# Gate product inside the first unit, decay matrices made together, log-sigmoid on ScalarE and the queries moved ahead of the convolution inputs in a one-layer mLSTM and Conformer step

## Chip, cores and metric

One Trainium2 chip, all 8 cores in one program. The metric is the device time of one execution in microseconds (us), of the slowest core. No core talks to another: core c computes the c-th block of 64 prompt frames and the c-th of 8 running streams, and rebuilds what it needs of the frames before its own.

## The reference, cut to what matters

```python
hin = rmsnorm(x, g_pre_mix)
z = hin @ w_in                               # q, k, v, o, i/f gates, conv a/b, gm, gc
it = z_i + b_i
lf = log_sigmoid(z_f + b_f)                  # 4 heads
b = cumsum(lf);  a = b + m0
dmat = where(causal, b_t - b_s + it_s, -inf)
m = max(a, max_s dmat)
w_state = exp(a - m);  w_intra = exp(dmat - m)
p = w_intra * (q @ k.T)
num = p @ v + w_state * (C0 @ q)
den = sum(p) + w_state * (n0 @ q)
h = num / max(|den|, exp(-m))                # then a norm over the head, times sigmoid(o)
...
u = z_ca * sigmoid(z_cb)
cv = silu(layernorm(depthwise_conv31(cache + u)))
merged = sigmoid(gm) * (h @ w_branch_m) + sigmoid(gc) * (cv @ w_branch_c)
x = x + rmsnorm(merged @ w_out)
x = x + rmsnorm(square(relu(rmsnorm(x) @ w_ff1)) @ w_ff2)
```

D_MODEL is 1024, there are 4 heads of 256, the kernel is 31 taps wide, D_FF is 4096, everything in float32. `w_intra` is called the decay matrix here; a core has one of 80x80 for each head (64 prompt frames and 16 of its stream).

## The kernel before, in words

The weights are streamed once. They lie in 38 units of two tiles each (`UNITS`), a tile is 128x2048 float32 or 1 MB, and tiles are numbered in that order, so unit u uses tiles 2u and 2u+1. A ring of 7 tiles (RAW) is filled by DMA from SyncE's queue: the load of tile n waits until tile n-7 has been multiplied (`tile_done`). ScalarE copies each tile to a rounded part HI (line 529, `hi`, a ring of 4: it waits for tile n-4 to be done), VectorE subtracts it to make the rest LO (line 740, `lo`, written over RAW), and TensorE makes each product from three matmuls of 512 columns, high by high, low by high, high by low (line 1078). 24 matmuls are one unit for 80 own frames, 12 a half (one tile).

Units of one kind belong together. "kv" is keys and values of a head, which needs five passes (slots) over its two tiles, for the frames of three chunks of 128, a rest, and the own frames. "q", "o", "gm" and "gc" are queries, output gates and merge gates for 512 columns, "cab" is a quarter of the convolution input and its gate. "wc", "wm", "wo", "f1" and "f2" are the later projections.

All other work hangs on slots in two tables written by hand: `PRE[slot]` is done before a slot's own evacuation (on TensorE: between its two halves, by `between`), `TAGS[slot]` after it. Each engine walks both lists in order, so these tables are the order of every engine's queue, and a wait at the front of a queue holds all that stands behind it. The parts that matter here:

- `ifs` (lines 617 and 880) splits the weights of the i/f gates into high and low. `gates` is their product on TensorE (from line 1233), its copy out of PSUM by ScalarE in 8 pieces (line 630), and the rows made of it on VectorE (`gates_rows`, lines 772 to 787); rows are 4 heads by 544 frames in WK.
- `log1` to `log4` are log-sigmoid, cumulative sum and running maxima (lines 795 to 827), with three ScalarE instructions (Exp, Ln, Exp) in `log1`. The last instruction, line 827, signals `own_rows`. `exps` on ScalarE then makes the exponentials, and `cols` on TensorE turns them into columns (line 1258), of which `scale` makes weighted values.
- For each head: `state` (TensorE), `score` (QK and the exponent of the decay on TensorE, the Exp with a table load on ScalarE into WT, the product pT on VectorE), `read` (TensorE, then ST on ScalarE with `colo` as scale, then a chain of small VectorE instructions that ends in line 955), `update`, `carry`, `turn`. `turn` on TensorE waits for line 955.
- `tu` turns a convolution input; `tq` turns queries. `lnback` is the Silu of the convolution branch on ScalarE (line 586); its last copies CVH and CVL are the input of the "wc" units.
- `busy` at the start runs matmuls on zeros until the first weights are there.

Of the kernel before, what the change touches and what calls it, by code (L numbers as in the profile page):

```python
# [26 lines left out]
P = 128  # L27
# [19 lines left out]
PC = 3  # L47
# [15 lines left out]
UNITS = [("kv", 0), ("cab", 0), ("cab", 1), ("q", 0), ("cab", 2), ("o", 0), ("cab", 3), ("gm", 0), ("q", 1), ("kv", 1),  # L63
# [33 lines left out]
PRE[slot("kv", 0, 3)] += [(x_, 3) for x_ in ("hi", "lo")]  # L97
TAGS[slot("kv", 0, 3)] += [("sums", 0), ("sum", 0), ("sum", 1), ("sum", 2), ("ifs", 0)]
TAGS[slot("kv", 0, 4)] += [("sums", 1)]
for part_, s_ in (("gates", slot("cab", 0)), ("log1", slot("cab", 1)), ("log2", slot("q", 0)), ("log3", slot("cab", 2)),  # L100
                  ("log4", slot("o", 0))):
    PRE[s_] += [(part_, 0)]
PRE[slot("cab", 3)] += [("exps", 0)]
TAGS[slot("cab", 3)] += [("cols", 0), ("scale", 0)]
# [13 lines left out]
PRE[slot("gc", 1)] += [("read", HEADS - 1)]  # L118
# [32 lines left out]


# [19 lines left out]
def build(nc):  # L172
# [106 lines left out]

    KV, KVO, vwso = sb("KV", [CL, PC + 1, DH + DE]), sb("KVO", [OWN, DH + DE]), sb("vwso", [OWN, DE])  # L280
# [130 lines left out]
    with nc.Block() as block:  # L411
# [115 lines left out]
        def _(act):  # L527
# [78 lines left out]
            def parts(todo):  # L606
                for part, h in todo:
# [28 lines left out]
                    if part == "log1":  # L636
                        act.wait_ge(sem("r_abs"), 1)
                        f(row(3), row(3), "r_exp", ACT.Exp)
                        act.wait_ge(sem("r_exp"), 1)
                        f(row(4), row(3), "r_ln", ACT.Ln, bias=1.0)  # L640
                        act.wait_ge(sem("r_ln"), 1)
                        f(row(5), row(4), "r_inv", ACT.Exp, scale=-1.0)
                    if part == "exps":
# [12 lines left out]
                    if part == "score":
                        act.wait_ge(sem("t_s"), h + 1)
                        wait(act, "pT", h)
                        f(WT[:, :], B7[0:OWN, P:P + OWN], "wt", ACT.Exp, bias=colo[:, G_, h:h + 1])
                    if part == "read":  # L660
                        act.wait_ge(sem("t_st"), h + 1)
                        wait(act, "nd", h)
                        f(ST1[:, :], B6[0:OWN, 0:DE], "st1", ACT.Identity, scale=colo[:, WST, h:h + 1])
# [68 lines left out]
        def _(dve):  # L732
# [38 lines left out]
            def gates_rows():  # L771
# [97 lines left out]
            def parts(todo):  # L869
                for part, h in todo:  # L870
# [59 lines left out]
                    if part == "score":  # L930
                        dve.wait_ge(sem("wt"), h + 1)
# [518 lines left out]
```

## Time and profile before

| what | value |
|---|---|
| median of 3 runs | 401.69 us (401.19 to 404.41) |
| the profiled execution, its own time | 400.53 us |
| its span (slowest core, core 7) | 398.9 us |
| spans of the 8 cores | 394.3 to 398.9 us |
| TensorE, VectorE, ScalarE, GpSimd busy | 92%, 75%, 64%, 4% of the span |
| mean granted TensorE clock, core 7 | 0.971 |
| HBM read | 84.62 MB |

Times in rows are from the start of core 7's span. A row of a timeline is start, duration, engine, line, operation, output<-input with its shape and count; a bracket at its end is the idle time of the engine just before it and the instruction that ended it.

### The profile page before, as it was taken

How to read it: one execution, taken by the hardware profiler on the slowest of the kernel's cores; microseconds unless marked ns; L12 is line 12 of the kernel's file. 1: busy time of each engine (PE TensorE's matmuls, PEld its weight loads, DVE VectorE, ACT ScalarE, POOL GpSimd, SP SyncE). 2: the span in 40 equal slices, each digit the busy share in tenths (PEclk: the TensorE clock that was granted, in tenths of full speed). 3: DMA queues.
4: the chain of work that ended last, by engine and by line, in shares of the span. 5: the costliest groups of instructions: out<-in, count | busy, mean ns of one | idle time of the engine just before them, and what ended most of it. 6: DMA issues, size and time to landing. Idle time of an engine off the chain costs nothing.

```text
span 398.9 us, 5318 instructions; the slowest of 8 cores (394.3 to 398.9 us)
## 1 busy us (share of the span) xinstructions
PE 368.9 (92%) x1650; PEld 256.1 (64%) x1650; DVE 299.7 (75%) x318; ACT 255.2 (64%) x362; POOL 14.9 (4%) x19
## 2 busy tenths in 40 slices
PE   7789799877999999999999999789899999999893
PEld 5567587545767777777777676446576666666562
DVE  2897838999745996299718982698967998896782
ACT  2566539847654845888549259946657887775660
POOL 0140100000000000000000000000002000000000
PEclk9999799989899999999999999969999999999998
DMA  6999737968562029301998069949995999999961
GB/s 122 334 319 317 253 107 223 322 219 320 194 214 91 0 47 307 126 0 35 95 64 302 4 193 301 349 156 305 315 355 196 317 318 343 337 339 343 332 241 33
DMA packets 18331, 87.65 MB, mean 220 GB/s; under 512 B 4972, under 2 KB 5484, under 8 KB 8960
## 3 DMA queue, kind: packets, MB, share of 16 engines
q1 hardware_dynamic: 18304, 87.31, 72.7%
q8 instruction: 14, 0.23, 0.2%
q14 instruction: 13, 0.11, 0.1%
HBM read 84.62 MB, written 2.68 MB: 219 GB/s over the span
## 4 chain that ended last, share of the span: by engine, by line
PE 64%; DVE 13%; issue 8%; DMA 6%; ACT 5%; SPq 2%; DVEq 1%; POOL 1%; POOLq 0%; ACTq 0%
PE g L1078 52%; PE pair L1078 10%; DVE LO L740 5%; DMA RAW<-wts 3%; DMA WK<-xo 3%; PE t L1082 2%; ACT L529 1%; SPq L423 1%; DVE SS L760 1%; DVE WK L408 1%; SPq L427 1%; ACT HI L529 1%; DVE CV L973 1%; ACT WK L529 1%; ACT WK L586 1%
## 5 line engine op out<-in xcount | busy, mean ns | idle before, releaser
L740 DVE TENSOR_TENSOR LO<-RAW,HI 128x2048 fp32r<-128x2048 f32 (+2 forms) x82 | 172.4, 2127 | 10.8 <-ACT HI L529 9.4
L529 ACT ACTIVATE HI<-RAW 128x2048 fp32r<-128x2048 f32 (+2 forms) x82 | 146.0, 1787 | 39.7 <-DMA RAW<-wts 19.7
L1078 PE MATMUL g<-HI,XOH 128*80 128x512 f32 (+2 forms) x128 | 53.7, 419 | 5.0 <-DVE LO L740 5.0
L1078 PE MATMUL g<-LO,XOH 128*80 128x512 f32 (+2 forms) x128 | 52.7, 412 | 0.0
L1078 PE MATMUL g<-HI,XOL 128*80 128x512 f32 (+2 forms) x128 | 52.6, 411 | 0.0
L1078 PE MATMUL g<-HI,XPH 128*128 128x512 f32 x96 | 39.4, 411 | 4.8 <-DVE LO L740 3.1
L1078 PE MATMUL g<-LO,XPH 128*128 128x512 f32 x96 | 37.9, 395 | 0.0
L1078 PE MATMUL g<-HI,XPL 128*128 128x512 f32 x96 | 37.9, 394 | 0.0
L626 ACT ACTIVATE WK<-U,cst_sb 128x64 f32<-128x64 f32 x124 | 31.0, 406 | 0.8 <-DVE CV L973 0.8
L1078 PEld LDWEIGHTS g<-HI,XOH 128*80 128x80 f32 (+2 forms) x128 | 22.1, 173 | 14.2 <-issue 6.7
L1078 PEld LDWEIGHTS g<-LO,XOH 128*80 128x80 f32 (+2 forms) x128 | 22.0, 172 | 9.3 <-issue 0.7
L1078 PEld LDWEIGHTS g<-HI,XOL 128*80 128x80 f32 (+2 forms) x128 | 22.1, 173 | 8.6 <-issue 1.1
L1078 PE MATMUL g<-HI,FH 128*80 128x512 f32 x64 | 25.4, 397 | 1.1 <-DVE LO L740 1.1
L1078 PEld LDWEIGHTS g<-HI,XPH 128*128 128x128 f32 x96 | 18.1, 188 | 12.1 <-issue 8.3
L1078 PE MATMUL g<-HI,HFH 128*80 128x512 f32 x64 | 25.3, 396 | 0.4 <-DVE HFL L994 0.4
L1078 PE MATMUL g<-HI,FL 128*80 128x512 f32 x64 | 25.2, 394 | 0.0
L1078 PE MATMUL g<-HI,HFL 128*80 128x512 f32 x64 | 25.1, 391 | 0.0
L1078 PE MATMUL g<-LO,HFH 128*80 128x512 f32 x64 | 25.0, 391 | 0.0
L1078 PE MATMUL g<-LO,FH 128*80 128x512 f32 x64 | 24.9, 390 | 0.0
L973 DVE TENSOR_REDUCE CV<-WK 128x80 f32<-128x2480 f32 x8 | 21.9, 2736 | 0.8
L1078 PEld LDWEIGHTS g<-LO,XPH 128*128 128x128 f32 x96 | 18.1, 188 | 4.2
L1078 PEld LDWEIGHTS g<-HI,XPL 128*128 128x128 f32 x96 | 18.1, 189 | 3.6
(229 smaller groups left out, 522.0 us busy)
## 6 DMA issues: line engine op xcount, KB each, us to landing
RAW<-wts SPq DMA_DIRECT2D x72, 1024.0 KB, 8.7
RAW<-wts SPq DMA_DIRECT2D x6, 512.0 KB, 12.1
CTD<-ctd SPq DMA_DIRECT2D x1, 1028.0 KB, 25.9
ctp_o<-CTP SPq DMA_DIRECT2D x4, 257.0 KB
ctd_o<-CTD SPq DMA_DIRECT2D x4, 257.0 KB
WK<-xp SPq DMA_DIRECT2D x4, 256.0 KB, 8.9
RAW<-wts SPq DMA_DIRECT2D x4, 256.0 KB, 7.7
WK<-xo SPq DMA_DIRECT2D x1, 632.0 KB, 11.7
```

The lines of the kernel that those rows point to most:

```text
L408: return e.tensor_tensor(prod[k % 2][:, o:o + n, :], win, cw[:, k, :].unsqueeze(1).to_broadcast([P, n, CONV_W]), ALU.mult)
L423: sp.dma_start(RAW[:, n % R, a:b], wts[n, :, a:b]).then_inc(sem(loaded(n, x)), 16)
L427: sp.dma_start(raw_p[:, c, ks], xp_in[:, c, ks]).then_inc(sem(f"xp_in{c}_{x}"), 16)
L529: act.activation(o, i, fn, **kw).then_inc(sem(name), 1)
L586: ins = act.activation(CVS[:, 4 * x + k, :], four((part, h, x))[:, k, :], ACT.Silu, scale=vec("ln_g", 4 * x + k, 1), bias=vec("ln_b", 4 * ...
L626: ins = act.activation(prod[1][:, 0:LP, w], U[:, h, w:w + LP], ACT.Copy, scale=cw[:, h, w:w + 1])
L740: tt(LO[:, s, c], RAW[:, s, c], HI[:, n % HR, c].bitcast(F32), ALU.subtract).then_inc(sem("w_lo"), 1)
L760: dve.tensor_reduce(SS[:, o], x.rearrange("p k t -> p t k"), AX.X, ALU.add).then_inc(sem("ss"), 1)
L973: dve.tensor_reduce(CV[:, h, :], prod[h % 2], AX.X, ALU.add).then_inc(sem("cv"), 1)
L1078: return pe.matmul(o, w, x, start=start, stop=stop)
L1082: return pe.transpose(o, i, ident[0:n, 0:n])
```

## The change

It does these things:

1. `UNITS` puts the first queries ("q", 0) right behind ("kv", 0), and all four "cab" units behind it. The order of the units is kv0, q0, cab0, cab1, cab2, cab3, o0, gm0, q1 instead of kv0, cab0, cab1, q0, cab2, o0, cab3, gm0, q1. From q1 on it is as before.
2. The product of the gates is a part of its own, `if_product`, between the halves of the last slot of kv0; its weights are split one slot earlier. `gates` (the 5 small matmuls and VectorE's rows) is between the halves of q0.
3. Log-sigmoid: ScalarE makes Abs, Exp, Relu of the negative, Ln, Exp plus 1, and the inverse (six instructions of 4x544 in `log1`, now behind q0); VectorE keeps three in `log1` and one less in `log2`.
4. `exps` is behind cab3. `cols` and a new part `decays` are between the halves of o0: TensorE makes the exponents of all four heads' decays and ScalarE takes their Exp, three into a new place WT3 over CTP and one into WT. `score` keeps QK and the product.
5. ST of `read` is made by VectorE (from PSUM) instead of ScalarE. For the last head, all engines do `read` before the HI and LO of tile 33 instead of behind them.
6. `busy` at the start runs 16 matmuls instead of 10.

```diff
-UNITS = [("kv", 0), ("cab", 0), ("cab", 1), ("q", 0), ("cab", 2), ("o", 0), ("cab", 3), ("gm", 0), ("q", 1), ("kv", 1),
+UNITS = [("kv", 0), ("q", 0), ("cab", 0), ("cab", 1), ("cab", 2), ("cab", 3), ("o", 0), ("gm", 0), ("q", 1), ("kv", 1),
...
+PRE[slot("kv", 0, 4)] += [("if_product", 0)]
+TAGS[slot("q", 0)] += [("log1", 0)]
...
-TAGS[slot("cab", 3)] += [("cols", 0), ("scale", 0)]
+TAGS[slot("cab", 3)] += [("exps", 0)]
+PRE[slot("o", 0)] += [("cols", 0), ("decays", 0)]
+TAGS[slot("o", 0)] += [("scale", 0)]
...
+PRE[slot("gc", 1)].insert(0, ("read", HEADS - 1))
...
                     if part == "log1":
+                        act.wait_ge(sem("r_if"), 1)
+                        x_f = WK[32:32 + HEADS, 0:NG]
+                        f(row(3), x_f, "r_abs", ACT.Abs)
                         act.wait_ge(sem("r_abs"), 1)
-                        f(row(3), row(3), "r_exp", ACT.Exp)
+                        f(row(3), row(3), "r_exp", ACT.Exp, scale=-1.0)
+                        f(row(2), x_f, "r_neg", ACT.Relu, scale=-1.0)
                         act.wait_ge(sem("r_exp"), 1)
                         f(row(4), row(3), "r_ln", ACT.Ln, bias=1.0)
+                        f(row(6), row(3), "r_one", ACT.Identity, bias=1.0)
                         act.wait_ge(sem("r_ln"), 1)
                         f(row(5), row(4), "r_inv", ACT.Exp, scale=-1.0)
...
+                    if part == "decays":
+                        act.wait_ge(sem("t_decay"), 1)
+                        act.wait_ge(sem("cols"), 1)
+                        for h_ in range(HEADS):
+                            f(decay(h_), B7[0:OWN, h_ * OWN:(h_ + 1) * OWN], "wt", ACT.Exp, bias=colo[:, G_, h_:h_ + 1])
...
-                V.link(dve.tensor_copy(row(1), WK[32:32 + HEADS, 0:NG]))
-                V.link(ts(row(2), row(1), 0.0, None, ALU.min))
-                stt(row(3), row(2), 2.0, row(1), ALU.mult, ALU.subtract).then_inc(sem("r_abs"), 1)
+                dve.sem_inc(sem("r_if"), 1)
...
-                dve.wait_ge(sem("r_exp"), 1)
-                V.link(ts(row(6), row(3), 1.0, None, ALU.add))
-                V.link(ts(row(6), row(6), -1.0, None, ALU.add))
-                V.link(tt(row(6), row(3), row(6), ALU.subtract))
+                dve.wait_ge(sem("r_one"), 1)
+                V.link(stt(row(6), row(6), -1.0, row(3), ALU.add, ALU.subtract))
                 dve.wait_ge(sem("r_inv"), 1)
-                V.link(tt(row(6), row(6), row(5), ALU.mult))
+                V.inc(tt(row(6), row(6), row(5), ALU.mult))
+                dve.wait_ge(sem("r_neg"), 1)
+                V.link(stt(row(2), row(2), -1.0, row(4), ALU.mult, ALU.subtract))
...
-                        dve.wait_ge(sem("st1"), h + 1)
...
+                        V.link(ts(ST1[:, :], B6[0:OWN, 0:DE], colo[:, WST, h:h + 1], None, ALU.mult))
...
+                        for h_ in range(HEADS):
+                            o = slice(h_ * OWN, (h_ + 1) * OWN)
+                            mm(B7[0:OWN, o], hot(h_, OWN), own[:, 3, :], True, False)
+                            ins = mm(B7[0:OWN, o], ident[0:OWN, 0:OWN], mask, False, True)
+                        ins.then_inc(sem("t_decay"), 1)
...
-            busy(B7, 10)
+            busy(B7, 16)
```

**Place one, `log1`.** On VectorE before, from the bias of the gates' rows (L784) to the second convolution input UT (L1039); WK are the rows, LO the low parts of weight tiles:

```order
L784 TENSOR_SCALAR WK<-WK,cst_sb 36x544
L785 COPY WK<-WK 4x544
L786 TENSOR_SCALAR WK<-WK 4x544
L787 SCALAR_TENSOR_TENSOR WK<-WK 4x544
L1039 SCALAR_TENSOR_TENSOR UT<-g,rsc,SB 110x256
L740 TENSOR_TENSOR LO<-RAW,HI 128x2048 x2
L795 TENSOR_SCALAR WK<-WK 4x544
L796 TENSOR_SCALAR WK<-WK 4x544
L797 TENSOR_TENSOR WK<-WK 4x544
L799 TENSOR_TENSOR WK<-WK 4x544
L1039 SCALAR_TENSOR_TENSOR UT<-g,rsc,SB 110x256
```

The same place on VectorE in the changed kernel, where the LO are those of tiles 6, 7 and 8:

```order
L797 TENSOR_SCALAR WK<-WK,cst_sb 36x544
L753 TENSOR_TENSOR LO<-RAW,HI 128x2048
L806 SCALAR_TENSOR_TENSOR WK<-WK 4x544
L808 TENSOR_TENSOR WK<-WK 4x544
L810 SCALAR_TENSOR_TENSOR WK<-WK 4x544
L753 TENSOR_TENSOR LO<-RAW,HI 128x2048
L1049 SCALAR_TENSOR_TENSOR UT<-g,rsc,SB 110x256
L753 TENSOR_TENSOR LO<-RAW,HI 128x2048
```

Seven instructions of four partitions became three, and one LO instead of two and a UT stands between the bias and them.

On ScalarE in the changed kernel, from the evacuation of kv0's own frames (KVO) to the first gate of a convolution input (SB); the six WK are `log1`, the HI behind them those of tiles 7 and 8:

```order
L711 ACTIVATE KVO<-g,rsc 80x512
L538 ACTIVATE HI<-RAW 128x2048 x2
L719 ACTIVATE QT<-g,rsc 80x512
L538 ACTIVATE WK<-WK 4x544 x6
L538 ACTIVATE HI<-RAW 128x2048 x2
L538 ACTIVATE SB<-g,rsc 110x256
```

Before, three WK stood between the HI of tile 7 and that of tile 8; now six stand ahead of both, and the first SB is behind those.

**Place two, `cols`.** On TensorE in the changed kernel, between the halves of o0 (tiles 12 and 13): the columns of the exponentials (own, WK, mix), then the exponents of the four decays (cst_sb holds the identity and the mask):

```order
L1092 MATMUL pair<-cst_sb,own 80x4 x4
L1092 MATMUL pair<-cst_sb,WK 128x4 x3
L1092 MATMUL pair<-cst_sb,mix 128x4
L1088 MATMUL pair<-own,cst_sb 128x2 x4
L1088 MATMUL pair<-own,cst_sb 80x80
L1088 MATMUL pair<-cst_sb 80x80
```

The last two rows stand there four times, once a head. Before, the first four rows stood behind both halves of cab3 (tiles 12 and 13), and each head's two decay matmuls in its own score.

**Place three, the last read.** On VectorE before, in gc1: pT of the last head, the low parts of tile 32, of the convolution branch (CVL), of tile 33, and then the read (ND and BN_STATS are its first two):

```order
L933 TENSOR_TENSOR pT<-WT,pair 80x80
L740 TENSOR_TENSOR LO<-RAW,HI 128x2048
L860 TENSOR_TENSOR CVL<-WK,CVH 128x320 x2
L740 TENSOR_TENSOR LO<-RAW,HI 128x2048
L940 TENSOR_TENSOR ND<-ST_64,pair 80x257
L942 BN_STATS sm<-ND 80x6
```

The same in the changed kernel:

```order
L943 TENSOR_TENSOR pT<-WT,pair 80x80
L753 TENSOR_TENSOR LO<-RAW,HI 128x2048
L870 TENSOR_TENSOR CVL<-WK,CVH 128x320 x2
L949 TENSOR_SCALAR ST_65<-pair,colo 80x257
L950 TENSOR_TENSOR ND<-ST_65,pair 80x257
L952 BN_STATS sm<-ND 80x6
```

The read with its new first instruction stands ahead of the low part of tile 33, which comes behind the read's last instruction.

## Rows read from the trace of the kernel before

**Rows 1.** Stretches of core 7: length, busy time (count) by engine, clock, DMA share.

```profile
core 7: us, PE busy (x) PEld busy (x) DVE busy (x) ACT busy (x) POOL busy (x), PEclk, DMA share, GB/s
...
46.00:50.00 4.00, 4.00 (x11) 2.88 (x10) 2.46 (x7) 0.00 (x0) 1.01 (x1) 0.50 0.54 211
...
99.00:103.00 4.00, 4.00 (x12) 2.46 (x12) 1.41 (x6) 3.96 (x4) 0.00 (x0) 0.57 0.70 252
111.00:227.00 116.00, 116.00 (x514) 84.49 (x513) 81.26 (x93) 74.61 (x177) 1.63 (x3) 1.00 0.53 107
262.00:269.00 7.00, 7.00 (x22) 4.24 (x21) 6.63 (x6) 1.92 (x1) 0.00 (x0) 0.67 0.18 69
...
310.00:373.00 63.00, 63.00 (x297) 41.11 (x296) 55.84 (x40) 46.58 (x38) 0.00 (x0) 1.00 1.00 333
```

**Rows 2.** Timeline of TensorE in the gate stage, where it had waited.

```profile
44.35 1.19 PE L1078 MATMUL pair<-ones,SS 128*128 128x1 f32 x8 [2.77 <-DVE SS L760]
...
82.00 0.43 PE L1078 MATMUL g<-HI,XOH 128*80 128x512 f32 x1 [2.29 <-DVE LO L740]
...
97.75 0.29 PE L1082 MATMUL pair<-cst_sb,own 4*80 4x4 f32 x4 [1.62 <-ACT own L529]
```

**Rows 3.** Timeline of VectorE, 58 to 76 us.

```profile
58.06 0.72 DVE L774 TENSOR_TENSOR WK<-WK 36x544 f32<-36x544 f32 x1 [6.51 <-ACT WK L529]
...
60.70 0.43 DVE L785 COPY WK<-WK 4x544 f32<-4x544 f32 x1
...
67.57 0.42 DVE L795 TENSOR_SCALAR WK<-WK 4x544 f32<-4x544 f32 x1
...
75.64 0.70 DVE L802 TENSOR_TENSOR WK<-WK 4x544 f32<-4x544 f32 x1
```

**Rows 4.** The chain that ended last: start, length, engine, line.

```profile
50.93 6.45 PE pair L1078 x58
...
106.80 4.39 PE pair L1078 x24
...
119.22 5.58 PE g L1078 x24
```

**Rows 5.** Timeline of ScalarE, 56 to 98 us.

```profile
56.37 1.60 ACT L529 ACTIVATE WK<-pair 36x80 f32<-36x80 f32 x8 [11.36 <-PE pair L1078]
...
62.74 1.28 ACT L529 ACT_TABLE_LOAD   x1
64.03 2.16 ACT L529 ACTIVATE WK<-WK 4x544 f32<-4x544 f32 x3
...
95.15 1.28 ACT L529 ACT_TABLE_LOAD   x1 [2.53 <-DVE own L827]
```

**Rows 6.** Timeline of TensorE: the exponent of one head's decay.

```profile
110.53 0.36 PE L1078 MATMUL pair<-own,cst_sb 4*80 4x80 f32 x2
110.82 0.37 PE L1078 MATMUL pair<-cst_sb 80*80 80x80 f32 x2
```

**Rows 7.** Timeline of TensorE around the start of wc1.

```profile
259.07 0.33 PE L1082 MATMUL t<-cst_sb,ND 80*128 80x80 f32 x2 [1.74 <-DVE ND L955]
261.16 0.69 PE L1078 MATMUL g<-HI,CVH 128*80 128x512 f32 x1 [1.76 <-DVE LO L740]
```

**Rows 8.** Timeline of ScalarE, 243 to 252 us.

```profile
243.76 1.28 ACT L529 ACT_TABLE_LOAD   x1
...
249.85 1.95 ACT L529 ACTIVATE HI<-RAW 128x2048 fp32r<-128x2048 f32 x1
```

**Rows 9.** Timeline of VectorE, 251 to 259 us.

```profile
251.90 2.29 DVE L740 TENSOR_TENSOR LO<-RAW,HI 128x2048 fp32r<-128x2048 f32 x1 [1.27 <-ACT HI L529]
254.11 0.41 DVE L940 TENSOR_TENSOR ND<-ST,pair 80x257 f32<-80x257 f32 x1
...
258.73 4.48 DVE L740 TENSOR_TENSOR LO<-RAW,HI 128x2048 fp32r<-128x2048 f32 x2
```

**Rows 10.** A stretch of core 3, columns as in the first group, TensorE alone.

```profile
260.00:280.00 20.00, 17.32 (x78) 1.00 0.81 264
```

More of the change, by code:

```diff
@@ L96 @@
 TAGS[slot("kv", 0, 2)] += [("sum", PC + 1)]
-PRE[slot("kv", 0, 3)] += [(x_, 3) for x_ in ("hi", "lo")]
-TAGS[slot("kv", 0, 3)] += [("sums", 0), ("sum", 0), ("sum", 1), ("sum", 2), ("ifs", 0)]
+PRE[slot("kv", 0, 3)] += [("ifs", 0)] + [(x_, 3) for x_ in ("hi", "lo")]
+TAGS[slot("kv", 0, 3)] += [("sums", 0), ("sum", 0), ("sum", 1), ("sum", 2)]
+PRE[slot("kv", 0, 4)] += [("if_product", 0)]
 TAGS[slot("kv", 0, 4)] += [("sums", 1)]
-for part_, s_ in (("gates", slot("cab", 0)), ("log1", slot("cab", 1)), ("log2", slot("q", 0)), ("log3", slot("cab", 2)),
-                  ("log4", slot("o", 0))):
+TAGS[slot("q", 0)] += [("log1", 0)]
+for part_, s_ in (("gates", slot("q", 0)), ("log2", slot("cab", 1)), ("log3", slot("cab", 2)), ("log4", slot("cab", 3))):
     PRE[s_] += [(part_, 0)]
-PRE[slot("cab", 3)] += [("exps", 0)]
-TAGS[slot("cab", 3)] += [("cols", 0), ("scale", 0)]
+TAGS[slot("cab", 3)] += [("exps", 0)]
+PRE[slot("o", 0)] += [("cols", 0), ("decays", 0)]
+TAGS[slot("o", 0)] += [("scale", 0)]
 for j_ in range(4):
@@ L117 @@
 TAGS[slot("gc", 0)] += [("score", HEADS - 1)]
-PRE[slot("gc", 1)] += [("read", HEADS - 1)]
 TAGS[slot("wc", 0)] += [("turn", HEADS - 1)]
@@ L278, in build @@
     rows = over("rows_sb", [W_N], F32, at_ctp, 0, HEADS)
+    WT3 = over("WT3", [HEADS - 1, OWN], F32, at_ctp, (HEADS - 1) * 2 * DE + 2, OWN)
+    assert W_N <= (HEADS - 1) * 2 * DE and (HEADS - 1) * OWN + 2 <= 2 * DE
     KV, KVO, vwso = sb("KV", [CL, PC + 1, DH + DE]), sb("KVO", [OWN, DH + DE]), sb("vwso", [OWN, DE])
@@ L302, in wait, with decay @@
             e.wait_ge(sem(name), v)
+    def decay(h):
+        return WT3[:, h, :] if h < HEADS - 1 else WT[:, :]
     class Chain:
@@ L627, in parts @@
                         ins.then_inc(sem("prod"), 1)
-                    if part == "gates":
+                    if part == "if_product":
                         act.wait_ge(sem("t_gates"), 1)
-                        act.wait_ge(sem("ss"), PC + 2)
+                        act.wait_ge(sem("ss"), 1)
                         ext, rem = OWN + PC * CL, OWN + PC * CL + EXT
@@ L652, in parts @@
                         f(own[:, 6, :], own[:, 2, :], "w_exp", ACT.Exp, scale=-1.0)
+                    if part == "decays":
[3 more added lines that the diff above has]
+                            f(decay(h_), B7[0:OWN, h_ * OWN:(h_ + 1) * OWN], "wt", ACT.Exp, bias=colo[:, G_, h_:h_ + 1])
                     if part == "state":
                         act.wait_ge(sem("t_ct"), h + 1)
+                        if h == HEADS - 1:
+                            act.wait_ge(sem("pT"), h)
                         f(CTP[:, h, :, :], PB45[:, :, 0:DE], "ct")
[L656 to L663, printed above, removed]
             act.wait_ge(sem("g_set"), 1)
@@ L792, in log_rows1 @@
             def log_rows1():
-                dve.wait_ge(sem("r_exp"), 1)
-                V.link(ts(row(6), row(3), 1.0, None, ALU.add))
-                V.link(ts(row(6), row(6), -1.0, None, ALU.add))
-                V.link(tt(row(6), row(3), row(6), ALU.subtract))
+                dve.wait_ge(sem("r_one"), 1)
+                V.link(stt(row(6), row(6), -1.0, row(3), ALU.add, ALU.subtract))
                 dve.wait_ge(sem("r_inv"), 1)
-                V.link(tt(row(6), row(6), row(5), ALU.mult))
+                V.inc(tt(row(6), row(6), row(5), ALU.mult))
+                dve.wait_ge(sem("r_neg"), 1)
+                V.link(stt(row(2), row(2), -1.0, row(4), ALU.mult, ALU.subtract))
             def log_rows2():
-                V.link(tt(row(6), row(6), row(4), ALU.add))
-                V.link(tt(row(2), row(2), row(6), ALU.subtract))
+                V.link(tt(row(2), row(2), row(6), ALU.add))
                 V.link(tt(row(2)[:, ps], row(2)[:, ps], rows[:, W_VALID:W_VALID + NPRIOR], ALU.mult))
@@ L1232, in parts @@
                         frame_sums(cols, "t_ss")
-                    if part == "gates":
+                    if part == "if_product":
                         pe.wait_ge(sem("ifl"), 1)
@@ L1249, in parts @@
                         ins.then_inc(sem("t_gates"), 1)
+                    if part == "gates":
                         pe.wait_ge(sem("rs"), 2)
```

10 lines of the change are left out of this document (5 added, 5 removed).

## The prediction

> **What bounds the kernel now.** I read the waits of TensorE first, then a table of stretches, then the timelines of the engines that it waits for. TensorE is busy 92% of the span, so there are few places to gain. From 111 to 227 us it has work all the time at the full clock, and again from 310 to 373 us, where the DMA engines are full too [rows 1]. Before 111 us lies the gate stage, and there TensorE waits: 2.77 us for the sums of squares, 2.29 for a low part of a weight tile, 1.62 for the exponentials [rows 2], with two shorter waits of the same kind as the second between. After such waits the granted clock was at its lower level (1.2 GHz): 0.50 from 46 to 50 us, 0.57 from 99 to 103 [rows 1]. A half unit of 12 matmuls takes 2.8 us at the full clock (half of 5.58, [rows 4]). The lower one after `cols` cost 0.43 of 4.0 us, 1.7 us.
>
> What does TensorE wait for? VectorE. It stands still 6.51 us before the gates' rows [rows 3], since ScalarE's copy waited 11.36 us for the gates' product [rows 5]; from 58.06 us to the last row instruction (the one that lets ScalarE go at 95.15, [rows 5]) it never stops: 36.9 us in which the low parts of tiles 6 to 13, three UT, one pair of query copies and all log rows stand in one line. So the end of the gate stage is VectorE's start plus VectorE's work plus its waits. The first matmul of q1 comes 16.0 us after own_rows, at 111.0 (behind the last decay exponent, [rows 6]).
>
> A third place is wc0 to wc1: TensorE waits 1.74 us for the last head's read and 1.76 us for tile 34 [rows 7], because VectorE got the low part of tile 33 and then the read only at 251.9, after ScalarE's HI of 249.85 [rows 8, 9].
>
> **The gate stage, step by step.** Times are on the old clock of core 7.
> - *Product earlier.* The product takes 6.45 less 1.2 for its five small matmuls, 5.2 us [rows 4], part of it at the lower clock; I take 5.1. Between the halves of kv0's last slot it runs from 38.5 to 43.6, the second half ends at 46.5. The sums are ready at 44.4, so the wait of 2.77 goes, and I expect the clock to stay up there.
> - *New waits behind it.* HI of tile 4 now stands behind ScalarE's copy of the product (1.60, [rows 5]) and ends at 47.2; VectorE idles 2.5 us for it, and LO 4 (2.2) stands ahead of the mean squares. GpSimd's root ends at 51.2, and TensorE waits 1.3 us in the middle of q0. SyncE's order is unchanged; tile 8 is loaded 5 us later, since tile 1 is done later, but lands at about 52, long before its HI. VectorE does LO 5, the clearing, and starts the gates' rows at 54.5 instead of 58.1: 3.6 earlier.
> - *Less on VectorE.* L785 to L787 go (60.70 to 62.43 with their links: 1.7), log1 falls from four instructions to three (0.8), log2 loses one of 0.70 (0.8 with its link) [rows 3]. 3.3 us in all.
> - *More on ScalarE.* Three of 4x544 take 2.16 us, a table load 1.28 [rows 5]. Six and the load: 57.3 to 62.2. "Exp plus 1" is ready at 61.7, while VectorE is done with LO 6 at 59.35: it waits 2.45 us. HI of tile 7 comes behind the six and ends at 64.0 (wait 0.15). The first SB stands behind the HI of tiles 7 and 8 and a load, and ends at 67.6, while VectorE is done with LO 7 at 66.3: 1.4 us more. Waits 4.0.
> - So own_rows comes at 54.5 + 36.9 - 3.3 + 4.0 = 92.1, 2.9 earlier than before.
> - *But `cols` has moved.* As before, exponentials and `cols` start 2.75 us after own_rows: at 94.9. Tile 12 is done at 91.0 (its low part is ready at 87.9), so TensorE idles 3.9. Then `cols` 1.4, the four decays 4 x 0.46 = 1.8 (start to start of [rows 6]), tile 13 (2.8), which used to run ahead of `cols`, gm0 5.8 with a transpose, the state and QK 4.2 (from 4.39, [rows 4]). q1 starts at 110.9. The lower clock that cost 1.7 before will be there again after an idle of 3.9, and is not in that 110.9: +1.7. What VectorE does behind `cols` (LO 15, columns, weighted values, LO 16 and 17, until 109.6) is in time.
>
> The gate stage is thus no gain: 112.6 against 111.0, +1.6. Bounds: none of the 4.0 of waits (-2.4), and VectorE as late as before (+4.5).
>
> **After q1.** The decays of heads 1 and 2 leave the stretch in which TensorE is the bound: -0.9. ST on VectorE is in the chain that ends in the convolution; no row shows it there, but the addition of the same form takes 0.41 [rows 9], and ScalarE's is no longer waited for: between 0 and +0.5, I take +0.3. Together -0.6.
>
> In gc0 the decay of head 3 goes (-0.46). Its Exp and the load of 1.28 at 243.76 [rows 8] go too, and so does the sigmoid load ahead of GC. So Silu starts 3.1 earlier and HI of tile 33 at 246.8. VectorE has CVL at 247.5, then the read: t_nd at 247.7, ST 0.5, chain of 4.6 (254.11 to 258.73, [rows 9]), LO 33 from 252.9 to 255.15 (before: 254.2), LO 34 at 257.4 (before: 261.0). TensorE waits 1.9 for tile 33, finds the read done, and starts wc1 at 258.3 instead of 261.16: -2.8, with the 0.6 it is -3.4. Bounds: 0 (if the Silu is late for another reason) and -4.5. In 262 to 269 us the clock was 0.67 on core 7 [rows 1], which costs 0.33 of 7.0, 2.3 us; core 3 had 1.00 over 260 to 280 [rows 10]. With one wait instead of two I take a little under half away: -1.0, bounds 0 and -2.3.
>
> From 304 us loads follow tiles done, so all shifts as one, though the DMA engines are full [rows 1]. The longer `busy` at the start (six more, 3 us) ends where TensorE waits for the first tiles anyway: 0, bounds -0.5 and +0.5. Other table loads that go (about 5 of 1.28) lie where ScalarE is not late: 0.
>
> **Sum:** +1.6 - 3.4 - 1.0 = -2.8. The profiled execution took 400.5, which gives 397.7. The median of the runs is 1.2 higher, so 398.9.
>
> **A rule weighed.** The load row ends when the next activation starts (62.74 + 1.28 and 64.03, [rows 5]), so I count 1.28. The Trainium skill ("ScalarE: Activation LUTs", What ACT_TABLE_LOAD costs) gives about 2.66 us for each change of table set, a drain included. By that, as an estimate, `log1` would end 1.4 later, and the sum would be -1.4 instead of -2.8.
>
> **Rivals.**
> - *The forecast* (45%): 398.9.
> - *The gate stage gains after all* (25%). ScalarE's instructions without a dependence overlap more than I count, VectorE loses none of the 4.0, and the rest as above: 394.9. For it: the six are on four partitions only and VectorE was never idle there. Against it: Abs, Exp, Ln and Exp depend on each other, and a load is between.
> - *The late gain isn't there* (18%). Tile 33 is held by the read in front of it and wc1 starts no earlier than before; only +1.6 - 0.6 is left: 402.7. For it: LO 33 has the read's 4.6 us ahead of it. Against: two loads and WT go out of ScalarE's line.
> - *Slower: the half tile behind `cols`* (12%). Tile 13 and the decays, 4.6 us, now run behind own_rows instead of ahead. Each us by which own_rows comes after 92.1 is paid in full; from 94.9 on the kernel is slower than before. If ScalarE's block makes VectorE wait 9 us instead of 4 (each later SB behind another HI), own_rows comes at 97.1 and the time is 403.9. For it: one row of 4x544 with one source takes 0.43 on VectorE [rows 3] and 0.72 on ScalarE (a third of 2.16, [rows 5]). Against it: after the first SB, no HI or SB is late in my walk. The Trainium skill ("ScalarE: Activation LUTs", Rules for kernel authors) says to use VectorE for relu and add, which speaks for this rival.
>
> **Numbers.** About 1% (4 us) is what a measurement of this kernel can tell from no change. Faster by more (below 397.7): nearly all of the second case, a quarter of the first: 0.36. Slower by more (above 405.7): half of the last, with something for what I don't see: 0.08. Within: 0.56. The range takes the gate stage without waits at the low end (394) and the last rival at the high end (404).
>
> **What would show it.** Right: no wait for SS; VectorE's gates' rows at 54 to 55; two waits of VectorE in `log1` of 2 to 3 and 1 to 2 us; own_rows at 91 to 93; TensorE waiting 3 to 5 us for the exponentials inside o0; q1 at 111 to 113; wc1 3 us earlier relative to the rest. Wrong: own_rows before 89 or after 95, a clock at its upper level after `cols`, wc1 waiting over 4 us for tile 33, or new table loads in front of Abs or Relu.

## The result, and the profile after

The changed kernel took 404.68 us (median of 20 runs, 403.46 to 435.22), the kernel before beside it 403.26 us (401.19 to 434.46). The ratio is 1.0037, 95% interval 1.0020 to 1.0054: slightly slower, where 0.993 (398.9 against 401.69) was forecast. On another chip, the first of four on which the experiments ran, the same changed kernel gave 1.0002 (0.9976 to 1.0027). So the change is worth nothing to a little less than nothing. (In some executions some cores run for a hundred microseconds and more at 0.81 of the clock; all ratios leave those out.)

The gate stage went as walked through, up to the columns. First TensorE's waits on core 7 after the change (to be read against [rows 2, 7]): the one for SS is gone, one of 1.10 us for the root has come, the columns wait 3.88 us, tile 33 waits 2.27 us.

```profile
51.44 1.21 PE L1088 MATMUL pair<-cst_sb,rsc 128*36 128x128 f32 x10 [1.10 <-POOL rsc L504]
...
94.14 0.39 PE L1092 MATMUL pair<-cst_sb,own 4*80 4x4 f32 x4 [3.88 <-ACT own L538]
...
98.44 0.55 PE L1088 MATMUL pair<-own,cst_sb 4*80 4x80 f32 x2
98.92 0.56 PE L1088 MATMUL pair<-cst_sb 80*80 80x80 f32 x2
99.41 0.55 PE L1088 MATMUL pair<-own,cst_sb 4*80 4x80 f32 x2
...
260.58 0.48 PE L1088 MATMUL g<-HI,CVH 128*80 128x512 f32 x1 [2.27 <-DVE LO L753]
```

The two rows at 98 us are one head's decay exponent. The next head's starts 0.97 us after it (99.41 less 98.44); in [rows 6] the same two took 0.46. The engine ran at half its clock. VectorE and ScalarE of the same core, gates' rows to the second wait:

```profile
54.74 0.72 DVE L787 TENSOR_TENSOR WK<-WK 36x544 f32<-36x544 f32 x1 [0.17 <-DVE WK L785]
...
60.91 0.71 DVE L806 SCALAR_TENSOR_TENSOR WK<-WK 4x544 f32<-4x544 f32 x1 [1.07 <-ACT WK L538]
...
66.86 0.48 DVE L1049 SCALAR_TENSOR_TENSOR UT<-g,rsc,SB 110x256 f32<-110x256 f32 x1 [1.25 <-ACT SB L538]
```

```profile
57.48 3.87 ACT L538 ACTIVATE WK<-WK 4x544 f32<-4x544 f32 x6 [1.12 <-DVEq L798]
...
64.98 1.28 ACT L538 ACT_TABLE_LOAD   x1
66.27 0.48 ACT L538 ACTIVATE SB<-g,rsc 110x256 f32<-110x256 f32 x1
...
91.54 1.28 ACT L538 ACT_TABLE_LOAD   x1 [4.67 <-DVE own L837]
```

The gates' rows start at 54.74 (58.06 in [rows 3]), and ScalarE is let go at 91.54 instead of 95.15 ([rows 5]): 3.6 us earlier. Then comes the loss. The stretches of core 7, as in [rows 1]:

```profile
46.00:50.00 4.00, 4.00 (x24) 2.90 (x22) 2.51 (x5) 3.95 (x4) 0.00 (x0) 1.00 0.52 174
...
92.00:96.00 4.00, 1.86 (x14) 1.89 (x14) 2.29 (x1) 3.72 (x9) 0.00 (x0) 0.69 0.86 254
96.00:100.00 4.00, 4.00 (x19) 2.99 (x19) 2.82 (x7) 0.46 (x1) 0.00 (x0) 0.50 0.04 14
100.00:104.00 4.00, 4.00 (x12) 2.50 (x13) 1.98 (x4) 2.77 (x5) 0.00 (x0) 0.53 0.00 0
...
262.00:269.00 7.00, 7.00 (x28) 4.34 (x27) 6.47 (x7) 3.22 (x4) 0.00 (x0) 0.84 0.69 247
```

The clock was up from 46 to 50 us (1.00, before 0.50), as forecast. But around and behind the columns it was at its lower level (1.2 GHz) for 10.2 us, from 93.6 to 103.8; the kernel before had 0.57 in one stretch of 4 us, 3.4 us at 0.50. One more thing appears in this profile that the one before did not have: a level of 0.81 for 4 to 15 us at a time on three pairs of cores (0 and 1, 2 and 3, 6 and 7), here core 6:

```profile
276.00:290.00 14.00, 13.67 (x58) 8.81 (x57) 12.60 (x10) 8.31 (x7) 0.00 (x0) 0.81 0.99 311
```

Where the time went, in starts of the same instruction, each the mean of the 8 cores of one profiled execution (us from the core's start). "After, again" is the changed kernel on the second chip, without any 0.81:

| from each timeline | before | after | after, again |
|---|---|---|---|
| own_rows done (VectorE's last row ends) | 93.8 | 91.6 | 91.1 |
| first matmul of `cols` | 96.5 | 94.3 | 93.8 |
| first matmul of q1 | 109.6 | 114.9 | 114.0 |
| first matmul of wc1 | 259.8 | 263.6 | 261.6 |
| first matmul of wo0 | 279.9 | 282.1 | 279.9 |
| end | 396.8 | 400.0 | 397.0 |

On the second chip, compared with before, the columns come 2.7 us earlier, q1 4.4 us later, wo0 at the same time as before. What the change wins ahead of `cols` (2.7) and between q1 and wo0 (170.3 to 165.9, 4.4) it gives back in the 20.2 us from `cols` to q1, which took 13.1 before (7.1).

The two cores without any 0.81 in the first profile (4 and 5) ended at 396.3 and 399.2 us, the other six at 399.3 to 401.9. But both kernels were slower on that chip than on the second: the kernel before took 403.26 us against 400.52, the changed one 404.68 against 401.07.

### The profile page after: what moved, and what is told of

Its sections match the earlier page's. It is cut to its first block, busy times and chain, and to the rows that moved or that the text cites. A ratio compares the mean times of both kernels' runs of the same rounds, so it can differ in the third digit from the quotient of the medians.

```text
span 401.9 us, 5323 instructions; the slowest of 8 cores (396.3 to 401.9 us)
## 1 busy us (share of the span) xinstructions
PE 372.9 (93%) x1662; PEld 260.2 (65%) x1662; DVE 297.9 (74%) x317; ACT 244.6 (61%) x353; POOL 14.1 (4%) x19
## 4 chain that ended last, share of the span: by engine, by line
PE 69%; DVE 9%; DMA 7%; issue 6%; ACT 4%; SPq 2%; POOL 1%; DVEq 0%; POOLq 0%; ACTq 0%
PE g L1088 56%; PE pair L1088 11%; DMA RAW<-wts 4%; DVE LO L753 4%; DMA WK<-xp 3%; PE t L1092 2%; ACT HI L538 1%; ACT WK L635 1%; SPq L436 1%; SPq L432 1%; DVE CV L983 1%; ACT L538 1%; PE t L1088 0%; DVE WK L817 0%; ACT QT L567 0%
## 5 line engine op out<-in xcount | busy, mean ns | idle before, releaser
L699 ACT ACTIVATE KV<-g 128x512 f32<-128x512 f32 x12 | 7.2, 596 | 23.8 <-PE g L1088 23.7
```

The costliest lines, as they stand in the source:

```text
L699: g_read(act.activation(KV[:, c, 0:WN], bank[0:CL, :], ACT.Copy), use)
```

## Experiments

All ratios are to the kernel before on the same chip, with their 95% interval. Starts (mean of 8 cores, as above) stand in the table at the end of this section. The lengths of the lower clock are from the clock records of each core.

**The changed kernel again** (no edit).

> The changed kernel itself, run again beside the others, as the yardstick: 1.002 to 1.005 of the kernel before. Theory (the loss is the lower TensorE clock behind the columns' transposes): its profile shows the granted clock 0.5 for some 10 us from about 92 us on again, on all cores. Rival (the loss is the third level, 0.81 for 4 to 15 us on pairs of cores, seen in the first profile only): if 0.81 is missing from this profile and the time is still 1.003 to 1.005, the third level is no part of the loss; if 0.81 is there again on most cores, it belongs to the change.

Measured: 1.0002 (0.9976 to 1.0027), not the 1.002 to 1.005 that I expected. 0.5 for 10.2 us around and behind the columns on six cores, 6.8 and 13.7 on the others, and no 0.81 on any core. The two intervals (1.0020 to 1.0054 and this one) just overlap. So the half clock comes with the change wherever it runs, and the 0.81 does not. Of the later profiles three had it: b5_cols_ahead and b4_again, both from one chip, for 3 to 15 us on pairs of cores, and b4_gates_old for most of 109 to 270 us on two pairs. In none of them was the whole change. How much of the 0.35% between the first two chips it makes stays open, since no run of the kernel before was profiled there with it.

**Zeros multiplied in the wait.**

```diff
 if part == "cols":
+    pe.wait_ge(sem("if"), 8)
+    busy(B6, 8)
     pe.wait_ge(sem("w_exp"), 5)
```

> The changed kernel with 8 products of zeros on TensorE in its wait ahead of the columns (their output is overwritten unread). Theory (the 3.9 us wait followed by small products brings 0.5 for 10.2 us, which costs 5.1 us): the granted clock stays at 1.00 or falls to 0.5 for at most 3.4 us, and the time falls by 3.4 to 5 us against the changed kernel, to some 0.988 to 0.995 of the kernel before. Rival (the lower clock comes whatever TensorE does there, from the load on all cores): the 0.5 stretch stays 10 us long or moves to another place, and the time is that of the changed kernel within 0.2%.

Measured: 0.9987 (0.9969 to 1.0006). The wait is 0.4 us, the lower clock lasts 6.8 us on five cores, 3.4 on two; core 0 has none, and there 16.0 us pass from the columns to q1. That is the number of the walk before its clock term was added (110.9 - 94.9), so everything above 16.0 in the changed kernel, 4.2 us, is the clock. The other cores of this run and of "after, again" bear it out: from the columns to q1 they took 17.5 us with 3.4 us of lower clock, 18.9 to 19.0 with 6.8, 19.7 to 20.5 with 10.2 and 21.2 with 13.7. The gain of this run is 1.0 us by the medians (401.07 to 400.05), 2.2 by the profiles, but the intervals of the two ratios overlap, and a ratio within 0.2% of the changed kernel's was the rival's time. My theory's time failed, since most cores still went to the lower clock: an idle stretch is one cause of it, not the only one.

**Decays apart from the columns, a tile later: an edit that moved only ScalarE's part.**

```diff
-PRE[slot("o", 0)] += [("cols", 0), ("decays", 0)]
-TAGS[slot("o", 0)] += [("scale", 0)]
+PRE[slot("o", 0)] += [("cols", 0)]
+TAGS[slot("o", 0)] += [("scale", 0), ("decays", 0)]
```

> The changed kernel with the products of the four decay matrices behind unit 6's tile (and behind the scaling of head 0) and no more right behind the columns. Theory: the lower clock begins at the same place, after the 3.9 us wait, but large products follow at once, so it lasts 3.4 to 6.8 us instead of 10.2, and 1.7 to 3.4 us come back: 0.994 to 1.000 of the kernel before. Rival (the wait alone sets how long the lower clock lasts): 0.5 for 10 us again, and the time of the changed kernel within 0.2%.

Measured: 1.0015 (0.9998 to 1.0032), 10.2 us at 0.5 on seven cores, 6.8 on one. The edit does not do what the expectation says. In the changed kernel "decays" is a part of ScalarE alone, the four Exp; TensorE makes the products at the end of its part `cols`. So the 16 small products stayed where they were, ahead of tile 13, which starts at 99.79 here (core 4):

```profile
94.48 2.20 PE L1088 MATMUL pair<-own,cst_sb 4*128 4x2 f32 x10
96.61 0.56 PE L1088 MATMUL pair<-cst_sb 80*80 80x80 f32 x2
...
99.51 0.56 PE L1088 MATMUL pair<-cst_sb 80*80 80x80 f32 x2
99.79 0.69 PE L1088 MATMUL g<-HI,XOH 128*80 128x512 f32 x1
```

What moved is ScalarE's Exp:

```profile
108.48 0.97 ACT L538 ACTIVATE WT<-pair,colo 80x80 f32<-80x80 f32 x4
```

In "after, again" it stood at 100.69 on the same core. So this run tests neither theory nor rival; it shows that the Exp can come 8 us later without a clear change of the time or of the clock. What the small products do is told by the next run alone.

**Decays in each head's own part, as before** (the changed kernel; in short).

```diff
 if part == "score":
-    pe.wait_ge(sem("wt"), HEADS)
     ...
+    mm(B7[0:OWN, P:P + OWN], hot(h, OWN), own[:, 3, :], True, False)
+    mm(B7[0:OWN, P:P + OWN], ident[0:OWN, 0:OWN], mask, False, True).then_inc(sem("t_s"), 1)
```

> The changed kernel with the decay matrices of each head made in its own score part, as before, and the columns alone ahead of tile 13. Theory: the columns come at the same time (93.8), the clock is 0.5 for 7 to 10 us behind them all the same (as in e3_decays_apart), the stretch from the columns to q1 gets shorter by two of the four heads' products, and the same work returns later: the time is that of the changed kernel within 0.3%, with wc1 up to 1.5 us later after q1. Rival (the 16 small products in a row are what the change loses): 2 to 4 us faster than the changed kernel.

Measured: its runs gave no ratio. By its profile the end is at 399.7 against 397.0: 2.7 us slower than the changed kernel. The lower clock behind the columns lasts 6.8 us on seven cores, 10.2 on one: without the 16 small products 3.4 us of it go, with the wait unchanged (3.89 us on five cores, 2.3 on three). q1 comes 2.7 us earlier, but from q1 to wo0 it takes 171.6 us instead of 165.9. Neither theory had this: the joint decays are worth more than they cost. The reason is in front of tile 33, core 4:

```profile
258.55 0.69 PE L1085 MATMUL g<-HI,CVH 128*80 128x512 f32 x1 [4.20 <-DVE LO L750]
```

The wait is 4.20 us instead of 2.27, and all eight cores then have 6.8 us at 0.5, where in "after, again" two have 3.4 and six none: 1.9 and some 3 us of the 5.7.

**The last read back behind tile 33's HI and LO.**

```diff
+PRE[slot("gc", 1)] += [("read", HEADS - 1)]
 ...
-PRE[slot("gc", 1)].insert(0, ("read", HEADS - 1))
```

> The changed kernel with the last head's readout back behind the HI and LO work of tile 33 (as before the change), the rest kept. My prediction put 2.8 us of gain down to this move: then this kernel is 2.5 to 3 us slower than the changed one (0.7%), with a wait of about 4 us ahead of tile 33 instead of 2.3. Rival (the late gain is not there, as the wait for the weights of tile 34 ends at the same time anyway): the same time as the changed kernel within 0.2%.

Measured: 1.0051 (1.0032 to 1.0070), 1.6 us slower than the changed kernel by the medians, 2.1 by the profiles (2.5 to 3 expected). On core 4 TensorE waits 0.71 us for the read and 1.76 for the low part of tile 34, as the kernel before did. The move of the read is a gain, though smaller than 2.8.

**The late part alone, on the kernel before.**

```diff
-PRE[slot("gc", 1)] += [("read", HEADS - 1)]
+PRE[slot("gc", 1)].insert(0, ("read", HEADS - 1))
 ...
-    act.wait_ge(sem("t_st"), h + 1)
-    wait(act, "nd", h)
-    f(ST1[:, :], B6[0:OWN, 0:DE], "st1", ACT.Identity, scale=colo[:, WST, h:h + 1])
 ...
-    dve.wait_ge(sem("st1"), h + 1)
+    V.link(ts(ST1[:, :], B6[0:OWN, 0:DE], colo[:, WST, h:h + 1], None, ALU.mult))
```

> The kernel before with the late part of the change alone: the last head's read ahead of the HI and LO work of tile 34, and the scaling ST on VectorE. By the traces so far, from the first matmul of q1 to the first of wo0 the change saves 4.4 us (170.3 to 165.9, mean of the cores), of which I put 0.9 down to the decays of heads 1 and 2 and some 1 to the load and Exp that leave ScalarE before the Silu. Theory (the late part is a real gain that the gate stage gives back): 2 to 3 us faster than the kernel before, ratio 0.992 to 0.995. Rival (the late gain needs the joint decays): within 0.2% of the kernel before.

Measured: 1.0014 (0.9997 to 1.0031): the rival. From q1 to wo0 170.5 us, as before. ScalarE and TensorE of its core 4 show why:

```profile
239.69 1.28 ACT L713 ACT_TABLE_LOAD   x1 [0.41 <-PE g L1075]
240.99 0.69 ACT L713 ACTIVATE GC<-g,rsc 80x512 f32<-80x512 f32 x1
241.69 1.28 ACT L530 ACT_TABLE_LOAD   x1
242.99 0.33 ACT L530 ACTIVATE WT<-pair,colo 80x80 f32<-80x80 f32 x1
243.33 1.28 ACT L587 ACT_TABLE_LOAD   x1
244.62 2.59 ACT L587 ACTIVATE WK<-t,cst_sb 128x80 f32<-128x80 f32 x8
```

```profile
256.11 0.43 PE L1075 MATMUL g<-HI,CVH 128*80 128x512 f32 x1 [4.23 <-DVE LO L737]
```

The Exp of the last decay stands between two loads, and the Silu behind them. Only when decay and loads are gone (in the changed kernel one load, at 247.53, then the Silu) does the earlier read bring something. By itself it turns two waits of 1.74 and 1.76 [rows 7] into one of 4.23, with 3.4 us at 0.5 behind it on all eight cores.

**Log-sigmoid as before, in the changed kernel** (in short).

```diff
-f(row(3), x_f, "r_abs", ACT.Abs)
-f(row(2), x_f, "r_neg", ACT.Relu, scale=-1.0)
-f(row(6), row(3), "r_one", ACT.Identity, bias=1.0)
 ...
+V.link(ts(row(2), row(1), 0.0, None, ALU.min))
+stt(row(3), row(2), 2.0, row(1), ALU.mult, ALU.subtract).then_inc(sem("r_abs"), 1)
```

> The changed kernel with the log-sigmoid as before: absolute value, minimum and 'Exp plus 1' on VectorE, only Exp, Ln, Exp on ScalarE. My walk gave VectorE 3.3 us less to do and 4.0 us of waits for that move, so own_rows would come within 1 us of the changed kernel's 91.1 either way (waits gone, work back), and the time is the same within 0.3%. Rival (the move is a real gain of up to 3.3 us): own_rows at 93 to 94.5, the kernel 2 to 3 us slower than the changed one. Rival on the other side (ScalarE's six instructions are dearer than they save): own_rows at 89 to 90, the wait ahead of the columns under 2.5 us, 1 to 2 us faster.

Measured: 1.0011 (0.9988 to 1.0035); `own_rows` at 92.3, 1.2 later than the changed kernel's 91.1, the end 1.1 later. The intervals overlap: the move to ScalarE is a small gain at best, where the walk had a loss of 0.7 (3.3 us of work less, 4.0 of waits more).

**Columns and decays behind tile 13, in the changed kernel.**

```diff
-PRE[slot("o", 0)] += [("cols", 0), ("decays", 0)]
-TAGS[slot("o", 0)] += [("scale", 0)]
+TAGS[slot("o", 0)] += [("cols", 0), ("decays", 0), ("scale", 0)]
```

> The changed kernel with columns and decays behind tile 13 (as the columns stood before) instead of ahead of it. Theory (the loss is the 3.9 us wait and the lower clock that follows): the 2.8 us of tile 13 fill most of the wait, which becomes about 1.1 us; the lower clock lasts 3.4 to 6.8 us instead of 10.2; q1 starts 3 to 5 us earlier than in the changed kernel (109 to 111 instead of 114.0), and the ratio to the kernel before is 0.989 to 0.993. Rival (q1 is bound by VectorE's work behind the columns, so nothing is won): q1 at 113 to 114 and the time within 0.2% of the changed kernel.

> The kernel e2_cols_behind again, beside its variants: the ratio to the kernel before was 0.987 (0.9845 to 0.9892) and should come out at 0.984 to 0.990 again, with q1 at 109 to 110 us. If it comes out above 0.993, the first result was a matter of which runs were left to compare.

Measured: 0.9869 (0.9845 to 0.9892), then 0.9899 (0.9877 to 0.9920). The columns start at the same time (93.7, against 93.8), but tile 13 is done by then, and q1 starts at 109.5 instead of 114.0. First TensorE at the columns, core 4, then the stretch with the clock as its third number from the end:

```profile
93.12 0.29 PE L1091 MATMUL pair<-cst_sb,own 4*80 4x4 f32 x4 [1.10 <-ACT own L537]
```

```profile
90.00:112.00 22.00, 20.90 (x101) 14.73 (x100) 14.42 (x18) 19.05 (x25) 0.00 (x0) 0.84 0.61 201
```

In "after, again" the same stretch of core 4 reads

```profile
90.00:112.00 22.00, 18.11 (x83) 13.01 (x82) 13.16 (x22) 13.96 (x21) 0.00 (x0) 0.77 0.43 159
```

The wait is 1.1 us instead of 3.9, which is tile 13's 2.8 us, and the clock is down for 6.8 us instead of 10.2, which is 1.7 us of work. Together 4.5 us, just the difference at q1. (On two cores of this run, and three of e2_again, TensorE does not wait at all and has 3.4 us behind the columns.)

**The mirror: columns ahead of tile 13, in the kernel before.**

```diff
-PRE[slot("cab", 3)] += [("exps", 0)]
-TAGS[slot("cab", 3)] += [("cols", 0), ("scale", 0)]
+PRE[slot("cab", 3)] += [("exps", 0), ("cols", 0)]
+TAGS[slot("cab", 3)] += [("scale", 0)]
```

> The kernel before with one thing of the change alone: the columns stand ahead of tile 13 instead of behind it. Theory (this place is what turned the change's gain into nothing): TensorE waits 4.4 us (1.6 and tile 13's 2.8) instead of 1.6 ahead of the columns, the lower clock behind them lasts 6.8 to 10.2 us instead of 0 to 3.4, q1 starts 4 to 6 us later than in the kernel before (113.5 to 115.5), and the ratio is 1.010 to 1.015. Rival (VectorE's work behind the columns sets q1, or the lost time is made up later): q1 within 2 us of the kernel before, ratio 0.998 to 1.005.

Measured: 1.0136 (1.0100 to 1.0172). q1 at 115.1 instead of 109.6. This one line, taken from the change, costs 5.1 us by the medians. The wait on core 4 is 2.83 us and not 4.4, because tile 12 ends later there: that core waited only 0.07 us in the kernel before too, and 2.8 is tile 13's share. But the lower clock is as long as expected (6.8 us behind the columns on seven cores and 10.2 on one, most with 3.4 more shortly before):

```profile
90.00:112.00 22.00, 19.18 (x79) 14.23 (x77) 13.72 (x23) 10.59 (x14) 0.00 (x0) 0.80 0.51 177
```

**Joint decays and late part, with the old gate stage** (b2_late with `("decays", 0)` put behind `("cols", 0)` in `TAGS[slot("cab", 3)]`, and the decay code of the change).

> The kernel before with the joint decays (behind the columns, which stay where they were, behind the tile) and the late part (the last read ahead, ST on VectorE), but with the old order of the gate stage and the log-sigmoid as before. Theory (the late gain of 4.4 us is the joint decays and the earlier read together, and the gate stage's new order is worth another 2.7 only if the columns stay behind the tile): columns at 96.5 as in the kernel before, q1 1.4 to 1.9 us later than there (111.0 to 111.5), from q1 to wo0 166 us instead of 170.3, end 2.5 to 3 us below the kernel before: ratio 0.992 to 0.994. Rival (the late gain depends on the new gate stage too): ratio 0.998 to 1.002.

> The kernel b4_gates_old again, whose runs left only one to compare. From its cores with an undisturbed clock: from q1 to wo0 165.1 to 166.7 us, the end at 392.8 to 398.0. Theory (joint decays with the earlier read are worth 1.5 to 2.5 us net, and the new gate stage some 2 more if the columns stay behind the tile): ratio 0.993 to 0.997, between the kernel before and e2_again. Rival (the gate stage's new order is worth nothing): 0.987 to 0.990, like e2_again.

Measured: no ratio from the first set, 0.9951 (0.9931 to 0.9972) from the second. From q1 to wo0 165.3 us: the late gain is all there without the new gate stage. The columns stand at 96.6 as before, but q1 comes at 112.2, 2.6 us later than before and not 1.4 to 1.9: the lower clock behind the columns is longer by 3.4 us with the joint decays. With the new gate stage and the columns behind the tile, e2 gets another 0.5 to 0.8% (0.9899, 0.9869).

**Two variants of e2: zeros in what is left of the wait, and ScalarE's Exp of the decays a tile later.**

```diff
 if part == "cols":
+    pe.wait_ge(sem("if"), 8)
+    busy(B6, 4)
 ...
-TAGS[slot("o", 0)] += [("cols", 0), ("decays", 0), ("scale", 0)]
+TAGS[slot("o", 0)] += [("cols", 0), ("scale", 0)]
+PRE[slot("gm", 0)] += [("decays", 0)]
```

> The kernel e2_cols_behind with 4 products of zeros on TensorE ahead of the columns, in the 1.1 us wait that is left. Theory (the wait brings the lower clock): the 6.8 us at 0.5 behind the columns become 0 to 3.4 us, and the time falls by 1.5 to 3 us: 0.980 to 0.983. Rival (the small products of columns and decays bring the lower clock by themselves): still 6.8 us at 0.5 on most cores, and the time of e2_cols_behind within 0.2%.

> The kernel e2_cols_behind with the decays moved one half tile on, ahead of gm0's first half. Theory (a short wait alone costs one low stretch, the row of 16 small products behind it the second): 3.4 us at 0.5 instead of 6.8 behind the columns, 1 to 1.7 us faster than e2_cols_behind. Rival (the small products bring the lower clock wherever they stand, or the wait alone sets it): 6.8 us at 0.5 in all, and the same time within 0.2%.

Measured: 0.9892 (0.9872 to 0.9912) and 0.9901 (0.9879 to 0.9924), both the time of e2. The first has no lower clock behind the columns on five cores and 3.4 us on three; core 4:

```profile
90.00:112.00 22.00, 21.83 (x118) 15.66 (x117) 16.21 (x24) 18.92 (x25) 0.00 (x0) 1.00 0.63 216
```

But the zeros delay the columns themselves (94.9 instead of 93.7), and just these five cores have 3.4 us of lower clock at 253 to 255 us, at wc1, where most cores of e2 have none: q1 is at 108.8, but wo0 at 275.2, as in e2 (275.3). So the rival had the time right and the clock wrong. The second was meant to move the products too, but its edit again moves ScalarE's Exp alone; TensorE's order is that of e2, and so are the clock (6.8 us on five cores, 3.4 on three) and the time. It is a repetition of e2 and tests nothing more.

| kernel | ratio | `cols` | q1 | q1 to wo0 | end |
|---|---|---|---|---|---|
| after, again | 1.0002 | 93.8 | 114.0 | 165.9 | 397.0 |
| e1_fill8 | 0.9987 | 94.5 | 112.7 | 165.7 | 394.8 |
| e3_decays_apart | 1.0015 | 93.9 | 114.6 | 166.3 | 397.8 |
| e6_decays_old | | 93.8 | 111.3 | 171.6 | 399.7 |
| e4_read_back | 1.0051 | 94.3 | 114.7 | 167.1 | 399.1 |
| e7_log_old | 1.0011 | 95.1 | 115.4 | 165.8 | 398.1 |
| e2_cols_behind | 0.9869 | 93.7 | 109.5 | 165.8 | 391.5 |
| e8_behind_fill | 0.9892 | 94.9 | 108.8 | 166.4 | 391.6 |
| b2_late | 1.0014 | 96.5 | 109.5 | 170.5 | 396.6 |
| b4_again | 0.9951 | 96.6 | 112.2 | 165.3 | 394.3 |
| b5_cols_ahead | 1.0136 | 97.0 | 115.1 | 170.7 | 402.6 |

## Why the prediction was wrong

**The step that failed** is the clock behind the columns: "The lower clock that cost 1.7 before will be there again after an idle of 3.9 ... +1.7". I took the price of a wait of 1.62 us for one of 3.9 with 16 small products behind it. It was there, but three times as long: 10.2 us instead of 3.4. Of the 6.8 more, 3.4 go when the joint decays go (e6_decays_old), and 3.4 when tile 13 fills the wait (e2_cols_behind). From `cols` to q1 the changed kernel took 20.2 us; the walk without a clock term gives 16.0, which core 0 of e1_fill8 showed exactly with the clock up. So the term is 4.2 us, not 1.7: 2.5 of the missing 2.8 us. With +4.2 in the sum the forecast would have been -0.3 us, and the second chip measured 1.0002. (The 1.7 itself was a loss of speed, not of time: in the kernel before, the five cores with 3.4 us at 0.5 behind the columns took 13.2 us to q1, and the three without took 12.8, since TensorE then waits 0.9 us for kT, the turned keys, from VectorE.) On the first chip another 1.7 us is missing (404.68 less 403.26 is 1.4, against -0.3); the 0.81 stretches are a candidate, but no run ties them to the change, and on that chip the kernel before was slower too (by 2.7 us, the changed one by 3.6). The forecast time missed by 1.6 us more because the kernel before itself took 403.26 in the comparison, where I had 401.69.

**The gate stage's walk** held. No wait for SS, the upper clock at 46 us, the gates' rows at 54.74 (54.5 said), the columns' wait 3.88 (3.9 said; 2.3 on two cores, where tile 12 ran at the lower clock just before). The waits of VectorE in `log1` were 1.07 and 1.25 us where I had 2.45 and 1.4: I put a table load among ScalarE's six, and there was none, 3.87 us for all six against 4.9. So own_rows came at 91.5, not 92.1. The rival that the stage gains after all had this in part right (1.5 us less of waits), and still lost, by the clock behind the columns.

**The late part** held as a sum, not in its causes. From q1 to wo0 I had -3.4 and -1.0; measured -4.4. The -1.0 for the clock at wc1 was, if anything, too small: in the kernel before five cores had 6.8 us at 0.5 there and one 3.4, in "after, again" two cores had 3.4 and six none. But the earlier read alone brings nothing (b2_late), and without the joint decays its gain is gone (e6_decays_old); with them it is some 1.2 to 2 us (e4_read_back). What I booked under ScalarE's line ("two loads and WT go") is the larger share: with the read back in its old place e4_read_back already takes 167.1 us of the 170.3, and the decays that I booked as a small cost at the columns pay for it.

**The table load** of the rule weighed is read again in this profile: the activation ahead of the load ends at 64.96, 64.98 plus 1.28 is 66.26, and the next activation starts at 66.27. The measured 1.28 stands, and the 2.66 us of the Trainium skill ("ScalarE: Activation LUTs", What ACT_TABLE_LOAD costs) is not what this kernel pays; the kernel was slower than forecast for another reason.

**The slower rival** named the right place, "the half tile behind `cols`", and priced the wrong thing. I let it decide by how late own_rows comes. It decided at the forecast's own 91 to 92 us, since moving tile 13 from the covering side to the paying side costs its 2.8 us at any time, and the idle that it leaves lengthens the lower clock by 3.4 us, 1.7 more. The 2.8 was in my sum, inside the 16.0. This second 1.7 was not, and no bound held it: for the gate stage I bounded VectorE's waits and start, never the clock, though [rows 1] and [rows 10] showed it to differ from core to core at one place. b5_cols_ahead gives the price of this place by itself: 5.1 us.

## What to carry to other kernels

Work that is ready ahead of a wait is a cover; a change that speeds up what is waited for and puts the waiter one tile earlier in the queue pays for the cover twice, in the wait and in the clock after it. When a wait on TensorE grows, price the clock after it as a range up to several times the length seen after a short wait, and look for the edit that keeps the cover: here one line, columns behind the tile instead of ahead, turned 1.000 into 0.987 to 0.990. A gain late in a kernel can need two parts together (the joint decays free ScalarE, the earlier read uses it); test each alone on the old kernel before crediting either. And read in the trace that an edit moved what it was to move: twice here (e3, e9) a part's name stood for ScalarE's share only, and TensorE's order was untouched.

## What the runs showed of the hardware that I had not expected

- The lower clock behind the columns went with two things, the wait and the small products. Where the columns stand behind both tiles, all 24 cores of three profiles agree: without a wait and without joint decays none (before, b2_late, 7 cores), after a wait of 1.6 us 3.4 us (9 cores); with the joint decays 3.4 us without a wait and 6.8 after one of 1.6 (b4_again, 3 and 5 cores). The cores without a wait are those where tile 12 ran at the lower clock a few us before (in the kernel before, core 4 from 89.3 to 92.7). With the columns ahead of tile 13 it lasted mostly 6.8 us after a wait of 3.9 without joint decays (e6) and after one of 0.4 with them (e1), and 10.2 after 3.9 with them (after). So in these runs the wait and the small products each added about 3.4 us. With zeros multiplied in the wait and everything behind tile 13 (e8) five cores had none.
- A third level, 0.81, always on both cores of a pair, for 3 to 15 us at a time in three profiles; in b4_gates_old for 22 to 51 us at a time from 109 to 270 us, on one pair of each die, with 3.4 us at 0.50 between. The Trainium skill ("TensorE: Matmul & The Clock Gate", Seeing it yourself) knows such a level, 13/16, on a whole die once a third core of it runs dense matmuls, held while the load lasts. Here eight cores multiplied densely, mostly at 1.00 (116 us on end in [rows 1]), and where 0.81 came it was on pairs, not on a whole die: at 111 us of the changed kernel's first profile on one pair of each die only, for 4.0 and 15.3 us.
- Six activations of four partitions by 544 took 3.87 us on ScalarE, 0.65 each; the same form took 0.43 us in one VectorE copy [rows 3].
